# Weight casts of a hybrid encoder layer issued at other steps

### What does this kernel compute?

```
n = rms_norm(h, attn_norm_g)
q, k, v, xr, gr = split(n @ w_in)
y_attn = diff_attention(q, k, v, lam, rel_bias, subln_g, lambda_init)
y_lru  = bidirectional_rglru_group(xr, gr, ...)
h  = h + concat([y_attn, y_lru]) @ w_out
n2 = rms_norm(h, ffn_norm_g)
h  = h + (silu(n2 @ w_gate) * (n2 @ w_up)) @ w_down
out = rms_norm(h, final_norm_g)
```

### What does the change do?

The front issues 13 casts, beginning two positions earlier. The remaining 11 large pieces (gate and up) come every 9 steps from step 26, the 22 pieces of the down weights every 4 steps from step 128. The wait of the down tiles is split in two semaphores, one for each half of the feed-forward width. The fifth and sixth weight tiles are placed at step 130 of SyncE's order, where before they stood at 100 and 110.

```diff
--- before.py
+++ after.py
@@ -287,8 +287,8 @@
     for m in range(4 * NB):
         for d in range(2):
             gated(m, d)
-        if 4 <= m < 4 + 2 * FRONT_CASTS and m % 2 == 0:
-            cast(k, pool, (m - 4) // 2)
+        if 2 <= m < 2 + 2 * FRONT_CASTS and m % 2 == 0:
+            cast(k, pool, (m - 2) // 2)
 
 
 def pe_front(k, pe):
@@ -611,8 +611,9 @@
 
 CASTS = [("out", r) for r in range(DC)] + [("gate", r) for r in range(DC)] + [("up", r) for r in range(DC)] + \
         [("down", r) for r in range(FC)]
-FRONT_CASTS = 11
-CAST_AT, CAST_EVERY = 26, 4
+FRONT_CASTS = 13
+
+CAST_STEPS = [26 + 9 * n for n in range(11)] + [128 + 4 * n for n in range(22)]
 
 
 def cast(k, pool, n):
@@ -620,7 +621,8 @@
     what, r = CASTS[n]
     src, dst = {"out": (k.w_out_d, k.w_out_b), "gate": (k.w_gate_d, k.w_gate_b), "up": (k.w_up_d, k.w_up_b),
                 "down": (k.w_down_d, k.w_down_b)}[what]
-    pool.dma_start(out=dst[r * P:(r + 1) * P, :], in_=src[r * P:(r + 1) * P, :]).then_inc(k.d_cast[what], 16)
+    done = k.d_cast_down[r >= F0[1]] if what == "down" else k.d_cast[what]
+    pool.dma_start(out=dst[r * P:(r + 1) * P, :], in_=src[r * P:(r + 1) * P, :]).then_inc(done, 16)
 
 
 
@@ -749,9 +751,11 @@
         for i in range(NB):
             for what in LOADS:
                 n = load(i, *what)
-                yield k.at[k.last[n - WR]] if n >= WR else 60 + 10 * n
-                if i == 0 and what in (("out", 0, 0), ("gate", 0), ("up", 0), ("down", 0, 0, 0)):
-                    sp.wait_ge(k.d_cast[what[0]], 16 * (FC if what[0] == "down" else DC))
+                yield k.at[k.last[n - WR]] if n >= WR else (60 + 10 * n if n < 4 else 130)
+                if i == 0 and what in (("out", 0, 0), ("gate", 0), ("up", 0)):
+                    sp.wait_ge(k.d_cast[what[0]], 16 * DC)
+                if i == 0 and what[0] == "down" and what[2:] == (0, 0):
+                    sp.wait_ge(k.d_cast_down[what[1]], 16 * FH[what[1]])
                 if n >= WR:
                     sp.wait_ge(k.s_ffn, k.last[n - WR] + 1)
                 if what[0] == "out":
@@ -850,13 +854,10 @@
     pool.memset(k.mhalf[:], -0.5).then_inc(k.s_eps, 1)
     n = norms()
     due = next(n)
-    piece = FRONT_CASTS
     for g in range(k.end):
-        if g >= CAST_AT and (g - CAST_AT) % CAST_EVERY == 0 and piece < len(CASTS):
-            if g > LAG:
-                pool.wait_ge(k.s_pv, g - LAG)
-            cast(k, pool, piece)
-            piece += 1
+        if g in CAST_STEPS:
+            pool.wait_ge(k.s_pv, g - LAG)
+            cast(k, pool, FRONT_CASTS + CAST_STEPS.index(g))
         v = min(g // NT, NU) - 1
         if v >= 0 and g == close_step(v) + 3:
             rstd_heads(v)
@@ -1352,7 +1353,8 @@
             return st.enter_context(nc.psum_tensor("ps_" + name, list(shape), dt))
 
         k.d_prm, k.d_lam, k.d_wbd, k.d_rel, k.d_gv = sem("d_prm"), sem("d_lam"), sem("d_wbd"), sem("d_rel"), sem("d_gv")
-        k.d_cast = {what: sem("d_cast_" + what) for what in ("out", "gate", "up", "down")}
+        k.d_cast = {what: sem("d_cast_" + what) for what in ("out", "gate", "up")}
+        k.d_cast_down = [sem("d_cast_down%d" % i) for i in range(2)]
         k.s_dve0, k.s_act0, k.s_gvm, k.s_gv, k.s_zero = sem("dve_const"), sem("act_const"), sem("gv_mm"), sem("gv"), sem("zeros")
         k.d_win = {what: sem("d_win" + what) for what in COLS}
         k.d_xt = [sem("d_xt%d" % i) for i in range(XT)]
```

### What does the profiler show before the change?

The page is one execution under the profiler, slowest core; times in us unless marked ns, Lnnn a source line. Parts: engine busy times, 40 slices in busy tenths (PEclk is TensorE's granted clock), DMA queues, the critical chain, the costliest instruction groups (busy, mean ns, idle before and its releaser), DMA issues.

```text
span 2601.3 us, 49872 instructions; the slowest of 8 cores (2582.2 to 2601.3 us)
## 1 busy us (share of the span) xinstructions
PE 2353.8 (90%) x17046; PEld 1221.6 (47%) x17046; DVE 1265.5 (49%) x1804; ACT 1625.2 (62%) x1959; POOL 237.3 (9%) x381
## 2 busy tenths in 40 slices
PE   6988984849899999999999999999999999999898
PEld 2433432525455445554555555445545554555443
DVE  4887873314444554455444544444445444534433
ACT  3888877948656665666566656665566666656311
POOL 1212211101100100010001000100010000000100
PEclk9999996979999999999999999999989999999999
DMA  9557744796433343343334333433343244433444
GB/s 176 142 130 146 145 116 148 102 140 147 106 98 101 119 122 90 102 130 111 90 102 128 98 90 102 143 98 90 102 142 82 82 114 130 114 98 99 135 133 135
DMA packets 315001, 304.30 MB, mean 117 GB/s; under 512 B 12804, under 2 KB 277636, under 8 KB 313768
## 3 DMA queue, kind: packets, MB, share of 16 engines
q1 hardware_dynamic: 307592, 275.78, 37.4%
q0 software_dynamic: 7072, 25.17, 7.4%
q10 hardware_dynamic: 96, 0.16, 0.0%
HBM read 275.88 MB, written 69.75 MB: 133 GB/s over the span
## 4 chain that ended last, share of the span: by engine, by line
PE 65%; DVE 5%; ACT 5%; issue 4%; another core or an unknown queue 2%; DMA 1%; POOL 1%; DVEq 0%; SPq 0%; ACTq 0%; POOLq 0%
PE ps_f L975 22%; PE ps_o L899 15%; PE ps_f L988 11%; PE ps_s L884 11%; PE ps_f L951 4%; ACT sb_PT L1072 3%; PE ps_s L975 2%; ACT sb_P L1067 1%; DVE sb_oo L1147 1%; PE ps_s L988 1%; DVE sb_PT L1136 1%; DMA out<-sb_hblk 0%; DVE sb_hblk L1219 0%; PE ps_t L908 0%
## 5 line engine op out<-in xcount | busy, mean ns | idle before, releaser
L1072 ACT ACTIVATE sb_PT<-ps_s,sb_farb 128x1024 bf16<-128x1024 f32 x781 | 873.1, 1118 | 527.6 <-PE ps_s L884 524.2
L899 PE MATMUL ps_o<-sb_Vt,sb_PT 128*128 128x129 bf16 x8192 | 650.0, 223 | 41.6 <-DVE sb_PT L1136 33.8
L975 PE MATMUL ps_f<-sb_mix,sb_wr 128*128 128x512 bf16 x2640 | 662.3, 381 | 14.3 <-DVE sb_actT L1284 11.2
L899 PEld LDWEIGHTS ps_o<-sb_Vt,sb_PT 128*128 128x128 bf16 x8192 | 542.9, 99 | 278.1 <-issue 92.8
L884 PE MATMUL ps_s<-sb_q,sb_kT 64*128 64x512 bf16 x1906 | 377.2, 391 | 70.0 <-ACT sb_PT L1072 32.7
L975 PEld LDWEIGHTS ps_f<-sb_mix,sb_wr 128*128 128x128 bf16 x2640 | 218.4, 97 | 329.9 <-issue 139.5
L988 PE MATMUL ps_f<-sb_wr,sb_actT 128*128 128x512 bf16 x1300 | 326.1, 382 | 0.0
L1136 DVE TENSOR_TENSOR sb_PT<-sb_P,sb_strip 128x1024 bf16<-128x1024 f32 x184 | 224.4, 1224 | 169.6 <-ACT sb_P L1067 160.4
L1278 DVE SCALAR_TENSOR_TENSOR sb_tg<-sb_tg,ps_f 128x512 f32<-128x512 f32 x165 | 113.2, 686 | 386.5 <-ACT sb_tg L1090 386.5
L315 PE MATMUL ps_pj<-sb_nT,sb_w_in 128*128 128x512 bf16 x1024 | 259.5, 395 | 26.0 <-ACT sb_Vt L387 17.3
L1219 DVE TENSOR_TENSOR sb_hblk<-sb_hblk,ps_f 128x512 f32<-128x512 f32 x177 | 121.0, 685 | 310.3 <-PE ps_f L988 222.9
(11 more groups left out here) (118 smaller groups left out, 1780.5 us busy)
## 6 DMA issues: line engine op xcount, KB each, us to landing
sb_wr<-w_gate_b SPq DMA_DIRECT2D x88, 512.0 KB, 4.4
sb_wr<-w_up_b SPq DMA_DIRECT2D x88, 512.0 KB, 5.4
sb_wr<-w_down_b SPq DMA_DIRECT2D x80, 512.0 KB, 3.7
sb_xt<-x SPq DMA_DIRECT2D x32, 512.0 KB, 8.2
sb_wr<-w_out_b SPq DMA_DIRECT2D x32, 512.0 KB, 5.2
sb_hblk<-x SPq DMA_DIRECT2D x32, 512.0 KB, 4.7
out<-sb_hblk SPq DMA_DIRECT2D x32, 512.0 KB, 5.0
sb_A<-a_s SPq DMA_DIRECT2D x32, 256.0 KB, 3.5
```

Source lines behind the costliest of these rows:

```text
L899: m = pe.matmul(out_region(k, r), lhsT=k.PT[g % NPT][:, w, s * P:(s + 1) * P], rhs=k.Vt[:, kt, h, 0:129], start=(kt == 0 and r % 3 == 0), ...
L975: m = pe.matmul(bank, lhsT=w[:, j, f % 2 * P:(f % 2 + 1) * P], rhs=mix[:, j, :], start=(j == 0), stop=(j == DC - 1))
L1072: act.activation(out=k.PT[g % NPT][:], in_=slot(k, g)[:], func=AF.Exp, bias=k.farb[:, h, side:side + 1]).then_inc(k.s_p, 1)
```

### How fast was the old version?

| What | Value |
|---|---|
| time, median of 3 | 2600.93 us (2598.22 to 2874.22) |
| the profiled execution: its own time | 2602.66 us |
| its span on the slowest core (cores 2582.2 to 2601.3) | 2601.3 us |
| busy share of the span: PE, DVE, ACT, POOL | 90%, 49%, 62%, 9% |
| chain that ended last: PE, DVE, ACT | 65%, 5%, 5% |
| first scores of the woven stage | 438.38 us |
| first cast of the woven stage issued | 471.62 us |
| a gate piece, an up piece, a down piece (bf16 size) | 704, 704, 256 KB |
| median from issue to landing, 440 to 625 us: gate, up, down | 13.9, 32.3, 9.3 us |

### Did it help?

Run time went down by 1.3%.

The changed kernel took 2566.45 us, the median of 4 runs (2564.67 to 2567.06), against 2600.63 us before, now also of 4: a ratio of 0.987, 95% interval 0.9851 to 0.989, 34 us less. The profiled execution took 2566.7 us, with a span of 2565.4 us on its slowest core (2544.3 to 2565.4).

A forecast was written before the change was run, and what follows sets the result against it. ScalarE was taken to set early attention's pace, about 1.05 us a step, broken once by TensorE's 33.8 us hole. 2601 less about 31, plus 2 for the front and small leftovers, gave about 2571 us, range 2558 to 2590.

The forecast's parts named there:

- That the hole goes as a whole: Early attention before the first feed-forward block: TensorE's one 33.8 us wait goes, the slowest core getting back about 31 us.
- TensorE's single wait of 33.8 us: TensorE waits for VectorE's biased product, VectorE having waited 51.2 us for recurrence loads while casts filled the DMA engines.
- one large piece per nine steps: At about 9.5 us spacing the large casts fit; the four recurrence loads, 0.9 MB, have about 30 us and land in time.
- The drain rate of 7.3 us per large cast: Large casts issued from 471.6 us on landed by about 566 us, some 7.3 us each, estimated from issue times and longest landing.
- thirteen large casts at one per four steps: In early attention these casts had filled the DMA engines, 0.99 busy while TensorE did 6.68 us of work in 25.
- The sum: Whole kernel: 2601 less about 31 us for the hole, plus 2 for the front and small leftovers, about 2571 us.
- about 31 us back: Slowest core's return from its 33.8 us TensorE hole, since other cores show holes of 27 to 32 us.
- the clock: The clock's loss lies inside TensorE's hole, where ScalarE is the limit anyway, so nothing was added for it.
- 2 us for the two additional casts in the front: Allowance for two more front casts meeting DMA engines that are busy but not full.
- The way to slower: Engines about three quarters busy, other loads queued ahead of the recurrence's: an equal hole opens twice, near 2635 us, within 2%.

### Why was the prediction right?

The main cause of the 34 us: before, the casts queued more bytes in the first hundred attention steps than the DMA engines could move, and SyncE's loads starved beside them until TensorE stopped for about 32 us (27.1 to 34.4 on the eight cores). The change takes away that backlog. The stretch from the first scores to the first output projection fell from 194.0 to 158.4 us on the median core, and the rest stayed within 1961 to 1969 us.

**That the hole goes as a whole.** The forecast read TensorE's single wait of 33.8 us as caused by late recurrence loads behind a burst of casts, and held that the casts fit at one large piece per nine steps. Right: the wait fell to 0.4 us, and the loads that took up to 82.0 us landed within 9.7 us. Right, too, that it is a matter of volume: with the large casts back at every 4 steps and all else as in the change, 11 us of the stretch came back; with the pace of nine steps kept but the small casts put among the large, all of it came back (198.5 us). The drain rate of 7.3 us per large cast, the forecast's estimate, gave holes of 10 us for the first of these kernels, 30 for the second, and 22 to 24 for one in which only the small casts were moved; 5 to 10, 28 to 36 and 16 to 22 us were measured.

**Which part of the change did it.** The forecast blamed thirteen large casts at one per four steps, and gave the other moves no share. The wider spacing alone was a third. Made one after the other, the small casts moved away gave 12 us, two large ones moved to the front 12 us, the wider spacing 11 us. The later place of two weight tiles gave nothing: with it undone the stretch was 159.2 us.

**The sum.** 2571 us was forecast (its terms, 2601 less 31 plus 2, make 2572) and 2566.45 measured. Two terms were mis-sized, both small. The first was "about 31 us back", from a hole of 27 to 32 us on the other cores: it was 27.1 to 34.4 us, median 31.6, but the stretch gave 35.6. Two losses that the sum left out went with the hole. One is short stops of TensorE ahead of it for which the profile names no releaser ("issue"), 0.7 to 6.4 us in all between 450 and 615 us, most on the two cores with the shortest holes; after the change they are 0.2 us at most. Their cause is not shown. The longest, on core 6 of the kernel before:

```profile
525.27 0.61 PE L884 MATMUL ps_s<-sb_q,sb_kT 64*128 64x512 bf16 x2 [3.64 <-issue]
```

The other is the clock. The forecast added nothing for the clock, since it lay inside the hole where ScalarE is the limit; that was wrong. TensorE came out of the idle 33.8 us at the lower of its two levels, 1.2 of 2.4 GHz (granted clock 0.56 on average from 565 to 590 us, and 1.00 again from 590 us), and its first steps then were slower than ScalarE's exponentials (1.11 us), as the timeline of the slowest core of the kernel before shows:

```profile
580.76 1.03 PE L899 MATMUL ps_o<-sb_Vt,sb_PT 128*128 128x129 bf16 x8 [33.82 <-DVE sb_PT L1136]
581.88 0.61 PE L884 MATMUL ps_f<-sb_q,sb_kT 64*128 64x512 bf16 x2
582.42 1.05 PE L899 MATMUL ps_o<-sb_Vt,sb_PT 128*128 128x129 bf16 x8
583.40 0.61 PE L884 MATMUL ps_s<-sb_q,sb_kT 64*128 64x512 bf16 x2
583.94 1.05 PE L899 MATMUL ps_o<-sb_Vt,sb_PT 128*128 128x129 bf16 x8
```

A step took 1.5 us (582.42 to 583.94) where it takes 1.0 at full clock (544.04 to 545.05), for four steps: 2 us more. Together with this core's hole, 33.8 us, and its 0.7 us of short stops that makes 36.5 of the 37.2 us by which its stretch fell (195.9 to 158.7). The second term was 2 us for the two additional casts in the front. No such cost is seen: the first scores came at 424.7 to 438.4 us before and at 424.2 to 440.9 after, at 420.2 to 434.3 in three experiments with 13 casts in the front, and at 421.5 to 434.6 in three with 11.

**Why 34 and not 36.** The time is that of the slowest core, and that was one whose woven stage started late: at 438.4 us before, at 439.7 after. In the two profiled executions these cores differ by 35.9 us (39.2 less in the stretch, 1.3 more ahead of it, 2.0 more behind it); the one of the kernel before, 2602.66 us, was 2 us above its median. The spread of 14 to 17 us between cores is as large as half of the gain, and the change does not touch it.

**The way to slower.** The forecast feared casts at nine-step spacing that still keep the engines busy, with output weights and residual tiles queued ahead of the recurrence's loads. Nothing of this was seen. The third unit's loads landed within 9.7 us and VectorE's scan of it started without a wait; its one wait for recurrence data, 7.7 us, ended at 449.02 us, 21 us before the first cast of the woven stage.

**What the forecast did not name** is why loads of 0.9 MB starve for 82 us beside casts of 8 MB. With the large casts cut into strips of 704 columns, at the same bytes and pace, the same loads landed in 18.1 us: a queue's share of the engines went by the length of its packets. But that kernel's stretch was 196.4 us, no shorter, since the casts then came late and SyncE waited 25.5 us for them, and 19.4 us more in the issue of one load, with all later loads behind. There the run length decided only who waited. That the backlog itself had to go is not shown: strips together with a later weight tile were not run.

### What carries over to other kernels?

Before spreading background transfers over the steps of a loop, multiply: the time that one takes of the DMA engines, measured while they are full, against the time of the steps between two of them, small pieces and other queues included. If the background is over its share, ask which in-order queue stands behind it: the stop comes at the first consumer that runs dry, and taking that one load away only shows the next. Bytes that the stage doesn't need yet belong into another stage; a finer cut alone moved the wait here.

### What did the runs show of the hardware?

Two DMA queues with work shared the engines by packets and not by bytes: 514 packets against 460 in 75 us, the casts' mostly of 22528 bytes and the loads' of 1024 or 2048, which left the second queue 9.5 GB/s (0.71 MB in 75 us) of 116. With the casts in packets of 1408 bytes it got 66 GB/s (1.13 MB in 17 us) of 153; the packets, 1149 against 779, were shared less evenly there. One packet of 22528 bytes took a median of 3.1 us. A piece of 704 KB (1.4 MB read) cost the engines about 7 us, an estimate from thirteen of them in 95 us. SyncE, too, was held while its loads waited: issuing one 512 KB load took it 47.7 us in the kernel before. Whether a full queue held it is not shown.

```profile
525.94 47.70 SPq L788 DMA_DIRECT2D sb_hblk<-x  x1
```
